# Hybrid decoder layer: w_in streamed four times, and gather slots of two choices of 64 tokens

### What does this kernel compute?

```python
h = rms_norm(x) @ w_in                      # 1024 -> 3400 columns, w_in is 13.9 MB
att = sparse_attention(h)                   # indexer scores, top 256 keys, softmax
o   = retention(h)                          # chunks of 128 tokens, a carried state
x1  = x + concat(att, o) @ w_out            # 1024 x 1024
xb  = rms_norm(x1)
s1, s2 = scores of (xb @ w_q) against two sets of 128 keys, for 8 heads
eid, gate = the 16 best of the 128*128 experts for each token and head
hval = einsum('thkd,td->thk', u_emb[eid], xb)         # 128 experts per token
coef = gate * gelu(hval)
y = x1 + einsum('thk,thkd->td', coef, v_emb[eid])
return rms_norm(y), keys, values, states
```

### Which lines change?

- The projection has four passes over w_in: for tiles 0 and 1, 2 and 3, 4 and 5, and 6 to 8. The later three are steps at the head of the front stream of tiles 2, 4 and 6. They read w_in in halves of a piece, through six buffers, and stage in memory that the fronts use otherwise, so the ring is free after the first pass.
- A slot of a prompt tile holds two choices of 64 tokens in place of one choice of 128 tokens. Even slots serve tokens 0 to 63, odd slots 64 to 127. The diagonal is 64 wide, and the sums of the two slots of a pair go to the two halves of the output partitions, in turn.
- The normed rows lie twice, once in either half of the partitions; a transfer copies them there ahead of the tile's slots ("pack").
- The two norm weights come from TensorE (a column broadcast, times the identity) instead of a broadcast transfer into a buffer.
- The rotation uses two scratch rows instead of four, and GpSimd's descriptor scratch is set to 4096 bytes.

```diff
-FIRST = 2
+PASSES = [(0, 1), (2, 3), (4, 5), (6, 7, 8)]
+PASS = {t: p for p, tiles in enumerate(PASSES) for t in tiles}
+WBUF = 6
+HALF = P // 2
...
-def project_steps():
-
-    steps, late = [], None
+def project_steps(p):
+
+    tiles = PASSES[p]
+    steps = [Step("fetch", tiles[0], p, "", 0, 1, 9.0)]
+    for t in tiles:
+        steps.append(Step("rows", t, 0, "P", 2.6, len(steps), 1.8))
+        steps.append(Step("scale", t, 0, "D", 5.0, len(steps), 0.3))
+    late = None
     for n in range(PIECES):
-        for t in range(FIRST, TILES + 1):
+        for t in tiles:
...
-PERIOD, LEAD, LAST, ROW, LATENCY, NEAR = 400.0, 150.0, 1.3, 2.62, 3.4, 0.4
+PERIOD, ROW, LATENCY, NEAR = 400.0, 2.62, 3.4, 0.4
+FRONT_DUE = [(-1200.0, -800.0), (-400.0, 0.0), (-150.0, 400.0), (400.0, 750.0), (700.0, 1200.0), (1200.0, 1550.0),
+             (1500.0, 2000.0), (2000.0, 2350.0), (2350.0, 2870.0)]
...
-    fronts = [Stream(front_steps(t), (t - 2) * PERIOD - LEAD, PERIOD if t < TILES else LAST * PERIOD) for t in range(TILES + 1)]
-    backs = [Stream(back_steps(t), (t - 1) * PERIOD, 0.9 * PERIOD) for t in range(TILES + 1)]
+    fronts = []
+    for t, (begins, ends) in enumerate(FRONT_DUE):
+        ahead = project_steps(PASS[t]) if t and t == PASSES[PASS[t]][0] else []
+        fronts.append(Stream(ahead + front_steps(t), begins, ends - begins))
+    backs = [Stream(back_steps(t), (t - 1) * PERIOD if t else -2 * PERIOD, 0.9 * PERIOD) for t in range(TILES + 1)]
...
+            def load_half(p, h):
+                c0, w = COLS[h // 2]
+                dst, done, _ = half_buffer(p, h)
+                c = KC * c0 + h % 2 * 4 * w
+                sp.dma_start(dst[:, 0:4 * w], w_in[:, c:c + 4 * w]).then_inc(done, 16)
...
+                elif what == "pack":
+                    copied(sp, ("wffn", t, 1))
+                    if t < TILES:
+                        for g in range(2):
+                            here, there = slice(HALF * g, HALF * (g + 1)), slice(HALF * (1 - g), HALF * (2 - g))
+                            sp.dma_start(xp[there, t % 2, g, :], xp[here, t % 2, g, :]).then_inc(packed, 16)
...
             def sums(t, k):
-                W = P if t < TILES else NS
-                for s in range(PAIR * k, PAIR * k + PAIR):
-                    n = SLOTS * t + s
-                    pe.wait_ge(diag_ready, n + 1)
-                    for j in range(2):
-                        mm = nc.tensor.matmul(yacc[0:W, 512 * j:512 * (j + 1)], diag[:, n % 4, 0:W],
+                W = HALF if t < TILES else NS
+                n0 = SLOTS * t + PAIR * k
+                pe.wait_ge(diag_ready, n0 + PAIR)
+                for j in range(2):
+                    for n in range(n0, n0 + PAIR):
+                        p0 = HALF * (n % 2) if t < TILES else 0
+                        mm = nc.tensor.matmul(yacc[p0:p0 + W, 512 * j:512 * (j + 1)], diag[:, n % 4, 0:W],
                                               ring[:, n % RING, D + 512 * j:D + 512 * (j + 1)],
                                               start=False, stop=False, skip_group_check=True)
-                    mm.then_inc(row_used, 1)
+                        if j:
+                            mm.then_inc(row_used, 1)
...
                     if t == 0:
-                        pool.wait_ge(rotated, len(turned_at))
-                        copied(pool, ("proj", TILES, PIECES - 1))
+                        pool.wait_ge(rotated, ROTATED)
+                        copied(pool, ("proj", 1, PIECES - 1))
                         for i in range(HCS):
-                            pool.wait_ge(hc_out[i], 16 * stores[i])
-                        pool.wait_ge(keys_kept, len(kept_no))
+                            pool.wait_ge(hc_out[i], 16 * passed[0][i])
+                        pool.wait_ge(keys_kept, kept_by[0])
                     pool.wait_ge(chosen, t + 1)
```

More of the change, by code:

```diff
@@ L165, in claims @@
     elif what == "nT":
-        names += [("nT", t, g) for g in range(2)]
+        names += [("nT", t, h) for h in range(2 if t < TILES else 1)]
     elif what == "keys":
         names.append(("keys", t, part))
+    elif what == "wrow":
+        names += [("wffn", t, j) for j in range(2)]
+    elif what == "frow":
+        names += [("wfin", t, j) for j in range(2)]
     return names
@@ L355, in advance @@
         self.at += 1
-PERIOD, LEAD, LAST, ROW, LATENCY, NEAR = 400.0, 150.0, 1.3, 2.62, 3.4, 0.4
+PERIOD, ROW, LATENCY, NEAR = 400.0, 2.62, 3.4, 0.4
+FRONT_DUE = [(-1200.0, -800.0), (-400.0, 0.0), (-150.0, 400.0), (400.0, 750.0), (700.0, 1200.0), (1200.0, 1550.0),
+             (1500.0, 2000.0), (2000.0, 2350.0), (2350.0, 2870.0)]
 def make_schedule():
-    s = [("rows", 0, 0), ("rows", 1, 0)]
+    s = [(what, t, 0) for t in PASSES[0] for what in ("rows", "scale")]
     for n in range(PIECES):
@@ L408, in heads, with blocked @@
             yield "back", backs[back]
-        if not projected:
-            yield "project", project
+    def blocked(entry):
+        names = (claimed + claims(*entry))[max(len(claimed) - 4, 0):]
+        return any(freed_later(name) not in listed and freed_later(name) for name in names[:-4])
     def candidates():
@@ L416, in candidates @@
             ready = stream.ready()
-            names = (claimed + claims(*e.entry))[max(len(claimed) - 4, 0):]
-            if any(freed_later(name) not in listed and freed_later(name) for name in names[:-4]):
+            if blocked(e.entry):
                 continue
@@ L423, in candidates @@
                 ready = max(ready, keyed[t - 1])
[L424 to L427, removed]
+            if what in ("load", "fetch") and t:
+                ready = max(ready, mixed[t - 1])
             if what == "resid":
@@ L433, in candidates @@
         t, k = dot
-        if t in chosen and projected:
+        if t in chosen:
             at = arrival(t, k)
@@ L457, in make_schedule @@
             start = max(clock[on], start)
-        if kind in ("front", "back", "project"):
-            stream = project if kind == "project" else fronts[front] if kind == "front" else backs[back]
+        if kind in ("front", "back"):
+            stream = fronts[front] if kind == "front" else backs[back]
             e = stream.head()
@@ L472, in make_schedule @@
                 mixed[t] = end
-            if stream.head() is None and kind == "project":
-                projected.append(end)
-            elif stream.head() is None and kind == "front":
+            if stream.head() is None and kind == "front":
                 front += 1
@@ L479, in make_schedule @@
                 back += 1
+        elif kind == "frow":
+            t = len(rowed)
+            s.append(("frow", t, 0))
+            claimed += claims("frow", t, 0)
+            clock["P"] = start + 2.0
+            rowed[t] = clock["P"] + 0.3
         elif kind == "unit":
@@ L513, in build @@
     kept_no = {e[1:]: k for k, e in enumerate(e for e in schedule if e[0] == "keep")}
+    kept_by = [max(k for e, k in kept_no.items() if PASS[e[0]] == p) + 1 for p in range(len(PASSES))]
     pieces = [e[1:] for e in schedule if e[0] == "piece" and e[1]]
@@ L521, in build, with column @@
         stored_by.append(stores[k % HCS])
+        passed[PASS[t]] = list(stores)
+    rope_by = [16 * (1 + max(p and tiles[-1] - 1, 0)) for p, tiles in enumerate(PASSES)]
     score_no = {n[1:]: k for k, n in enumerate(n for n in short if n[0] == "score")}
     turned_no = {n[1:]: k for k, n in enumerate(n for n in short if n[0] == "pT")}
-    norm_no = {e: k + 1 for k, e in enumerate(e[0:2] for e in schedule if e[0] in ("resid", "finish"))}
+    def column(t, s):
+        return HALF * (s % 2) + s // 2 if t < TILES else s
     def rows(t):
@@ L571, in build, with staged, half_buffer @@
         wch = [weights[:, 16384 + 2048 * i:16384 + 2048 * (i + 1)] for i in range(3)]
[L572 to L577, removed]
+        chunked = "p (k n) -> p k n"
+        xT = [weights[:, 22528 + 1024 * t:22528 + 1024 * (t + 1)].rearrange(chunked, k=KC) for t in PASSES[0]]
+        rot = [weights[:, 29952 + 144 * t:29952 + 144 * (t + 1)] for t in PASSES[0]]
+        for tiles in PASSES[1:]:
+            for k, t in enumerate(tiles):
+                xa.append(Hb[:, 1024 * k:1024 * (k + 1)])
+                xT.append(spare[:, 1024 * k:1024 * k + KC * rows(t)].rearrange(chunked, k=KC))
+                rot.append(spare[:, 2304 + 144 * k:2304 + 144 * (k + 1)])
+        first_hc = [weights[:, 31248 + 256 * i:31248 + 256 * (i + 1)] for i in range(HCS)]
+        later_hc = [spare[:, 2736 + 256 * i:2736 + 256 * (i + 1)] for i in range(HCS)]
+        wbuf = [ahead[:, 0, :], ahead[:, 1, :], mid[:].rearrange("p a n -> p (a n)")]
+        wbuf += [Hb[:, 1024 * k:1024 * (k + 1)] for k in range(3)]
+        def staged(t, n):
+            k = piece_no[(t, n)] % HCS
+            return (later_hc if PASS[t] else first_hc)[k], hc_out[k]
+        def half_buffer(p, h):
+            b = h % WBUF
```

(132 more changed lines are left out.)

141 lines of the change are left out of this document (73 added, 68 removed).

### Where does the old version spend its time?

One profiled execution on the slowest core, in us unless ns is written; L12 is line 12 of the kernel. 1 busy time (PEld: TensorE's weight loads), 2 busy tenths in 40 slices (PEclk: granted clock), 3 DMA queues, 4 the chain that ended last, 5 costly groups with the idle time before them and its releaser, 6 DMA issues.

```text
span 3638.6 us, 34869 instructions
## 1 busy us (share of the span) xinstructions
PE 3151.5 (87%) x10559; PEld 1700.6 (47%) x10559; DVE 2630.1 (72%) x6430; ACT 1264.1 (35%) x3630; POOL 1250.0 (34%) x1084
## 2 busy tenths in 40 slices
PE   8999996887898789888987899789877869897976
PEld 7878784442354335434543454345433424343421
DVE  5237455869668888889888978998856998443655
ACT  3222112542444326432642264227232323332322
POOL 0000002444344434443454344344332333342442
PEclk9999998999999999999999999999989989998999
DMA  5432326999999999999999999999998788999998
GB/s 197 178 104 73 103 69 282 380 422 421 415 417 421 418 387 419 421 413 392 421 414 383 386 385 421 364 377 405 377 391 312 278 312 327 418 381 364 399 422 342
DMA packets 200523, 1256.38 MB, mean 345 GB/s; under 512 B 25488, under 2 KB 41008, under 8 KB 58608
## 3 DMA queue, kind: packets, MB, share of 16 engines
q0 software_dynamic: 155520, 1128.34, 76.2%
q1 hardware_dynamic: 44816, 125.82, 9.5%
HBM read 1232.69 MB, written 20.72 MB: 344 GB/s over the span
## 4 chain that ended last, share of the span: by engine, by line
PE 46%; DVE 26%; DMA 21%; ACT 4%; issue 2%; POOL 1%; SPq 0%; ACTq 0%; POOLq 0%; DVEq 0%
PE yacc L1099 22%; DMA weights<-in_uv,eid 20%; PE bank L917 11%; DVE weights L1577 10%; DVE kv L1440 5%; DVE tiny L1439 5%; PE bank L1062 3%; PE bank L1036 1%; PE bank L988 1%; PE bank L1012 1%; DVE weights L1284 1%; POOL weights L1924 1%; ACT diag L1844 1%; PE bank L1003 1%; PE bank L1078 1%
## 5 line engine op out<-in xcount | busy, mean ns | idle before, releaser
L1099 PE MATMUL yacc<-weights,diag 128*128 128x512 f32 (+1 forms) x4224 | 1999.6, 622 | 350.1 <-ACT diag L1844 349.2
L1924 POOL DMA_INDIRECT weights<-in_uv,eid x1056 | 1222.1, 1157 | 2242.3 <-PE yacc L1099 1603.1
L1577 DVE CUSTOM_DVE_ANT_0 weights<-weights,xn 128x1024 f32<-128x1024 f32 x1056 | 1272.5, 1224 | 678.5 <-DMA weights<-in_uv,eid 666.1
L1099 PEld LDWEIGHTS yacc<-weights,diag 128*128 128x128 f32 (+1 forms) x4224 | 797.4, 195 | 1437.4 <-issue 895.8
L1834 ACT ACTIVATE gl<-hv 128x2 f32<-128x2 f32 x528 | 107.3, 203 | 1619.4 <-DVE hv L1577 1618.4
L917 PE MATMUL bank<-weights 128*128 128x256 f32 (+2 forms) x1792 | 389.5, 377 | 0.0
L1844 ACT ACTIVATE diag<-main,coef 128x128 f32<-128x128 f32 x1024 | 356.3, 394 | 31.7 <-PE yacc L1099 15.2
L917 PEld LDWEIGHTS bank<-weights 128*128 128x128 f32 (+1 forms) x1792 | 316.1, 184 | 64.2 <-issue 8.6
L1837 ACT ACTIVATE coef<-gl,gate 128x1 f32<-128x1 f32 x1056 | 253.3, 287 | 17.3
L1439 DVE MAX8 tiny<-kv 128x8 f32<-128x384 f32 (+6 forms) x224 | 244.9, 1093 | 2.5
L1440 DVE MATCH_REPLACE8 kv<-tiny,kv 128x384 f32<-128x384 f32 (+6 forms) x224 | 241.6, 1079 | 0.0
(11 more groups left out here) (245 smaller groups left out, 2210.2 us busy)
## 6 DMA issues: line engine op xcount, KB each, us to landing
weights<-in_w_out SPq DMA_DIRECT2D x72, 512.0 KB, 8.5
weights<-in_w_in SPq DMA_DIRECT2D x26, 1024.0 KB, 5.0
weights<-in_uv,eid POOLq DMA_INDIRECT x1056, 11.5
Hb<-h_scratch SPq DMA_DIRECT2D x7, 1700.0 KB, 10.6
h_scratch<-weights SPq DMA_DIRECT2D x91, 128.0 KB, 1.7
nw<-in_wffn SPq DMA_DIRECT2D x9, 512.0 KB, 8.1
nw<-in_wfin SPq DMA_DIRECT2D x9, 512.0 KB, 14.5
weights<-in_x_p SPq DMA_DIRECT2D x8, 512.0 KB, 3.7
```

The lines of the kernel that those rows point to most:

```text
L1099: mm = nc.tensor.matmul(yacc[0:W, 512 * j:512 * (j + 1)], diag[:, n % 4, 0:W], ring[:, n % RING, D + 512 * j:D + 512 * (j + 1)], start=Fal ...
L1577: ins = V.tensor_tensor_reduce(u, u, xn[:, t % 2, :], 1.0, 0.0, ALU.mult, ALU.add, hv[:, n % RING:n % RING + 1])
L1924: pool.indirect_dma_start(dst, None, table, bass.IndirectOffsetOnAxis(ap=ids, axis=0)).then_inc(s, 16)
```

### How long did it take before?

| | us |
|---|---|
| median of 3 runs | 3635.07 |
| lowest and highest | 3634.85, 3640.01 |
| span of the profiled execution | 3638.6 |
| TensorE busy | 3151.5 (87%) |
| VectorE busy | 2630.1 (72%) |
| ScalarE busy | 1264.1 (35%) |
| GpSimd busy | 1250.0 (34%) |

### What was predicted before the run?

DMA was taken as the limit: 1191 MB plus about 45 MB at 412 GB/s gives 3000 us, with 290 us ahead 3290 us, plus about 60 us lost around the passes 3350 us; range 3255 to 3470 us.

### Did it help?

Slower: a run takes 3.8% more time than it did.

The changed kernel takes 3776.22 us (median of 4 runs, 3765.91 to 3781.51) against 3634.97 us before (median of 4 runs: the three of the table above and one more). It is 141 us slower by the medians. The ratio over all runs is 1.0375, interval 1.036 to 1.039, which is 136 us; the gains of the experiments are reckoned from such ratios. The profiled execution has a span of 3779.7 us.

A forecast was written before the change was run, and what follows sets the result against it.

The forecast's parts named there:

- The earlier start: Before the gathers: tile 0's chain alone needs about 290 us, so the gathers start about 280 us earlier.
- The overlap of the halves: In TensorE's sums: two halves of 64 columns in different output groups overlap, eight records taking about 1.9 us.
- its worth: In the stretch of gathers: the overlapping halves give back some 900 us of TensorE, well over what is added.
- The bytes: DMA after 545 us: about 45 MB net (w_in, stored projections, less broadcast norms) on top of 1191 MB.
- VectorE ... stays below the DMA: In the stretch of gathers: VectorE gains some 130 us of rotations and norms and remains less full than DMA.
- about 60 us: In the gathers: time lost against 412 GB/s through gaps around the passes; the old 385 GB/s would lose 210 us.
- The forecast of 3060 us for the stretch: Gathers to the end: 3000 us of DMA at 412 GB/s plus about 60 us lost around the passes.
- The rival that was named: TensorE's halves don't overlap: 330 us more work, nothing given back, end near 3680 us; chance of slower 0.05.

### Why was the prediction wrong?

**The main cause.** The change starts the gathers 313 us earlier and makes the stretch of gathers 454 us longer: 141 us lost. 56 MB more account for 144 us of the 454, and 310 us come from a rate that fell from 388 to 354 GB/s. The largest part of that fall, 166 us, is VectorE's work, bunched by the order. The three later passes over w_in hold up the fronts for 720 us, in which VectorE is about half busy (385 of 720 us), none of the top-k's search for maxima (245 us in all) runs, and only 188 gathers leave, one in 3.8 us, against one in 2.9 us before. The fronts' top-k is then crowded into the time between and after the passes: in windows of 21 us, VectorE is 95% busy or more for 1197 us (924 before), the gathers fall to 313 GB/s there, and 288 us of DMA time are lost against 412 GB/s (122 before). Three runs show it. With the same instructions in an order with other due numbers the kernel took 3633.5 us, 144 us less and level with the kernel before; VectorE's full windows then lost 194 us. With the prompt tiles' top-k cut to 128 keys, which leaves out the choice among the others, it took 3608.0 us, 170 us less, and these windows lost 120 us; the same cut in the kernel before gave 27 us. Both together gave 3523.5 us, and the rate came back to 382 GB/s.

**The earlier start was right.** Forecast were some 280 us; the first gather left at 255.2 us in place of 568.2 us.

**The overlap of the halves was right, its worth was not.** Eight matmuls of the sums, 64 columns wide in two groups of output partitions, were to take about 1.9 us and take 1.94 us at full clock. But TensorE, waiting more, is granted 0.83 on average instead of 0.95, and at 1.2 GHz the same eight take 3.68 us; the sums' busy time fell from 1999.6 to 1337.0 us, 663 us and not 900. And it bought almost nothing: with the new slots alone, and w_in streamed twice as before, the kernel took 3627.9 us, 0.3% faster than before, with TensorE busy for 532 us less in the stretch of gathers. The DMA was the fuller resource there already (share 0.95 and 388 GB/s before, 0.96 and 390 with the slots).

**The bytes were too few.** Forecast were 45 MB more, measured 56 MB; at 412 GB/s the difference is 27 us. Which transfers make it up wasn't looked into.

**The step that failed** is "VectorE ... stays below the DMA" and, built on it, that the gathers would run at 412 GB/s but for about 60 us. VectorE was to gain some 130 us of work; it gained 178 us in the stretch of gathers (2537 against 2359). It does stay below on average: 2537 of 3524 us, 72%. But the ring holds eight slots, and a long stretch in which VectorE is full wasn't made good by those in which it idles: from 2205 to 2352 us GpSimd had no free row for 111 of 147 us, and the rate was 240 GB/s. The forecast of 3060 us for the stretch needed 404 GB/s; it got 354 GB/s, on more bytes: 3524 us. Against 412 GB/s that is some 500 us lost in place of 60.

**The rival that was named** for the other side, halves that don't overlap, isn't what happened. The time came out on that side by a way that the prediction had dismissed with one clause on VectorE.

**Smaller, and open.** The passes themselves are a second loss: 74 of the 310 us. With only half of each piece loaded and multiplied in the later passes the kernel took 3668.7 us, 108 us less, of which 21 MB explain 51 us; the passes then lost some 12 us, while VectorE's full windows lost 296 us, as before that edit. In 20 us of a pass the projection kept TensorE for 17.92 us, GpSimd waited for a sum behind it (32.1 us, its longest such wait, 7.0 us of which TensorE itself waited for a load), and the rate was 156 GB/s. How the loss divides between loads and TensorE's work wasn't separated. The other order's gain has both parts, by windows about 95 us where VectorE is full and about 58 us in the passes. Some 70 of the 310 us lie in windows of neither kind and stay open.

### What carries over to other kernels?

Work that is moved into a stretch must be checked against that stretch in pieces about as long as its buffers last, not against the average busy share: eight slots in flight cover some 23 us at 2.9 us a slot, and an engine that is 72% busy on average was full for a third of the time here. How long it stays full at a time matters more than how often: unbroken stretches of 126 us or more made up 399 us before and 924 us after, and lost 83 and 261 us. When a serial stream (here the fronts) gets a phase that uses one engine, its work for the other engine is compressed into what is left; spreading it is to be tried before counting on the start that was gained. And a scheduler's due numbers belong to the change: they were worth 144 us here with the same work.

### What did the runs show of the hardware?

TensorE, once relieved, was granted a lower clock. With 64-column halves its mean granted clock over the span fell to 0.829 in the changed kernel and 0.849 with the slots alone, on 2658 and 2629 us of busy time, while the kernel before, in its run with less top-k, kept 0.957 on 3144.4 us. The same eight matmuls of the sums took 3.68 us after 4.10 and 5.41 us of idle time, and 1.94 us after 1.11 us. So part of what the two column groups saved was given back; with the slots alone this cost nothing in the end.

Two groups of 64 columns halved the time (3.60 to 1.94 us for eight matmuls), and four groups of 32 in the kernel before took 1.06 us. The Trainium skill gives "up to 2×" and "up to 4×" for these in "TensorEngine Tiling (Array Packing)", Theoretical Speedup; the trace agrees, with 1.86 and 3.4 times.
